# First stage of a hybrid decoder layer: keys of 1536 tokens made without the shift, which enters the scores as a bias

## What was changed

The keys now come in six chunks of 512, 256, 256, 512, 256 and 256 tokens. For the first four (1536 tokens) `h` is made without the shift: ACT and DVE write high and low part, and POOL takes no part. What the shift adds to a key is the same for all tokens; it is got as an additional column (the shift itself, in two more columns beside the core's own 256 tokens), kept as `key_bias`, multiplied by the queries in the `mixers` stage, and given to the two sigmoids of the scores as their bias. The shift is added to the 1536 tokens later (`sum_again`, `high_again`, `low_again`), for the products that follow the keys. The load of the scale rows no longer goes through three buffers but into memory that is free until the keys of the first chunk are made, the shift rows are loaded after the eleventh `x` tile (times `c` by POOL, summed by ACT), `x` has eight slots, the loads stand in another order, `c` is loaded as one row and spread by PE, and the values are made in groups of four tiles.

```diff
-A_PIECES = [(0, 0), (1, 0), (0, 1), (1, 1)] + [(u, p) for u in range(2, len(A_UNITS) + 2) for p in range(2)]
+K_PIECES = KD // 2
+PAIR = 2 * UW
+A_PIECES = [(u, p) for u in range(2, len(A_UNITS) + 2) for p in range(2)]
 SPLIT_HERE = len(A_PIECES) - 2
...
-PRODUCTS = [("k", b // 2, b, c) for c in range(NC) for b in range(WB)]
-PRODUCTS += [("v", 2 + u, u, t) for u in range(2) for t in range(NT)]
+
+
+KEYS = [(0, 512), (512, 256), (768, 256), (1024, 512), (1536, 256), (PRE_T, OWN)]
+NK = len(KEYS)
+OWN_K = NK - 1
+SHIFTED = 4
+EXTRA = 2
+V_TILES = [range(12, 16), range(0, 4), range(4, 8), range(8, 12)]
+
+PRODUCTS = [("k", b // 2, b, c) for c in range(NK) for b in range(WB)]
+PRODUCTS += [("v", 2 + u, u, t) for ts in V_TILES for u in range(2) for t in ts]
...
+TURN_IN = {first_key(1) + 2: (2, {0: 0, 2: 1, 4: 2, 6: 3}), first_key(2) + 2: (3, {k: k for k in range(KD)}),
+           first_key(3) + 3: (4, {0: 0, 2: 1, 4: 2, 6: 3}), first_key(4) + 1: (5, {0: 0, 2: 1, 4: 2, 6: 3})}
+MODULATE_AT = {n: c for n, (c, _) in TURN_IN.items()}
+
+SECOND = {5: (0, 1), 6: (2, 3), 7: (4, 5)}
+ORDER = [p for k in range(KD) for p in [(0, k)] + [(1, i) for i in SECOND.get(k, ())]] + [(1, 6), (1, 7)]
+ORDER += [(c, k) for c in range(2, NK) for k in range(KD)]
+MADE = {p: i + 1 for i, p in enumerate(ORDER)}
+
+NORMALISE_AT = {4: 3, 7: 4, 8: 5, 13: 6, 14: 7}
+SUM_SHIFT_AT = {9: (0, 1), 11: (2, 3), 12: (4, 5), 13: (6, 7)}
+SHIFT_COL_AT = first_key(3) + 3
+
+ADD_SHIFT_AT = first_key(4)
...
-        def h(part, c, k):
-
-            at, width = CHUNKS[c]
-            if c == NC - 1:
-                return (ho_hi, ho_lo)[part][:, k, HALO:HALO + OWN]
...
+        def h(part, at, width, k):
+
+            if at == PRE_T:
+                return (ho_hi, ho_lo)[part][:, k, HALO:HALO + width]
             return (hp_hi, hp_lo)[part][:, k, at:at + width]
...
+            def load_keys_piece(j):
+                if j >= 2:
+                    sp.wait_ge(k_lo_done, 2 * (j - 1))
+                sp.dma_start(w["raw"][j % 2][:].rearrange("p (u n) -> p u n", u=2),
+                             w_all[A_UNITS[0]:A_UNITS[0] + 2, :, j * PAIR:(j + 1) * PAIR].rearrange("u p n -> p u n")
+                             ).then_inc(w_loaded[j % 2], 16)
+
...
-            def load_x(c):
-
-                after(sp, turned, KD * c)
-                for t in group(c):
-                    sp.dma_start(xt[:, t % 4, :], x[t * P:(t + 1) * P, :]).then_inc(x_loaded[t % 4], 16)
-
-            def load_mod(m):
-
-                after(sp, wm_used, m - 2)
-                sp.dma_start(wm[m % 3], w_mod[(m % 2) * KD + m // 2]).then_inc(wm_loaded[m % 3], 16)
-
...
+            def load_x(t):
+
+                if t >= SLOTS_X:
+
+                    c = next(c for c in range(NK) if t - SLOTS_X in tiles(c))
+                    sp.wait_ge(turned, BANK0[c + 1])
+                if t >= NTP - 2:
+
+                    sp.wait_ge(shift_summed, t - NTP + 2 + 5)
+                sp.dma_start(xt[:, t % SLOTS_X, :], x[t * P:(t + 1) * P, :]).then_inc(x_loaded[t % SLOTS_X], 16)
+
+            def load_scale(k):
+                sp.dma_start(scale_row[k], w_mod[KD + k]).then_inc(scale_loaded[k], 16)
+
+            def load_shift(k):
+                sp.wait_ge(turned, BANK0[2 if k % 4 < 2 else 3])
+                after(sp, shift_summed, k - 3)
+                sp.dma_start(xt[:, 4 + k % 4, :], w_mod[k]).then_inc(shift_loaded[k % 4], 16)
+
+            for t in range(4):
+                load_x(t)
+            load_scale(0)
+            load_keys_piece(0)
+            load_scale(1)
+            load_keys_piece(1)
+            load_scale(2)
+            load_x(4)
+            load_x(5)
+            load_scale(3)
+            load_keys_piece(2)
+            load_scale(4)
+            load_scale(5)
+            load_keys_piece(3)
+            load_scale(6)
+            load_scale(7)
+            for t in range(6, 12):
+                load_x(t)
+            for k in range(KD):
+                load_shift(k)
+            for t in range(12, NT):
+                load_x(t)
+            load_piece(0)
...
-            def turn_x(c, k):
-                m = KD * c + k
-                if k == 0:
-                    pe.wait_ge(xhat_done, 4 * min(c, LAST_PRE) + 4)
-                after(pe, h_part, m - 3)
-                for i, t in enumerate(tiles(c)):
-                    mm = nc.tensor.transpose(turn_bank(m)[:, i * P:(i + 1) * P], xt[:, t % 4, k * P:(k + 1) * P], ident[:])
-                mm.then_inc(turned, 1)
+            def turn_x(c, j, some=None):
+
+                m = BANK0[c] + j
+                if j == 0:
+                    pair = tiles(c)[0] // 2 + (len(tiles(c)) // 2 - 1 if some is None else some)
+                    pe.wait_ge(xhat_by_act, pair + 2)
+                    after(pe, xhat_by_dve, pair)
+                if m >= 4:
+                    pe.wait_ge(low_made, LOWS_OF[m - 4])
+                ts = tiles(c) if some is None else tiles(c)[2 * some:2 * some + 2]
+                for k in range(j * ks_in_bank(c), (j + 1) * ks_in_bank(c)):
+                    for t in ts:
+                        at = k % ks_in_bank(c) * KEYS[c][1] + (t - tiles(c)[0]) * P
+                        mm = nc.tensor.transpose(turn_bank(m)[:, at:at + P], xt[:, t % SLOTS_X, k * P:(k + 1) * P], ident[:])
+                if some != 0:
+                    mm.then_inc(turned, 1)
 
...
+                            if c == OWN_K and k == 0:
+                                pe.wait_ge(extra_done, 1)
+                        if kind == "v" and k == 0 and c < SHIFTED * 3 and n == min(m for m in range(n + 1) if PRODUCTS[m][0] == "v" and PRODUCTS[m][3] // 4 == c // 4):
+                            pe.wait_ge(h_lo_again, KD * (c // 4 + 1))
                         start, stop = k == 0, k == KD - 1
...
-                            mm = three_passes(nc, acc[n % NACC][:, 0:CHUNKS[c][1]], wk(0, u)[:, k, cols], wk(1, u)[:, k, cols],
-                                              h(0, c, k), h(1, c, k), start, stop)
+                            mm = three_passes(nc, acc[n % NACC][:, 0:width], wk(0, u)[:, k, cols], wk(1, u)[:, k, cols],
+                                              h(0, at, width, k), h(1, at, width, k), start, stop)
                         else:
                             mm = three_passes(nc, acc[n % NACC][:, 0:UW], wk(0, u)[:, k, :], wk(1, u)[:, k, :],
                                               h_tile(0, c, k), h_tile(1, c, k), start, stop, weights_first=False)
                         if k == KD - 1:
                             mm.then_inc(acc_done, 1)
 
+            spread_c()
             pe.wait_ge(ident_made, 2)
-            for k in range(4):
-                turn_x(0, k)
...
+            turn_x(1, 3)
             keys = states = 0
-            for n in range(WB + 2, NPROD):
-                kind, u, b, c = PRODUCTS[n]
-                products([n], (lambda k: (TURN_IN[n], k)) if n in TURN_IN else None)
+            for n in range(WB, NPROD):
+                c, steps = TURN_IN.get(n, (0, {}))
+                products([n], lambda k: (c, steps[k]) if k in steps else None)
                 if n == GATE_END + 2:
                     residual_gate()
 
...
+            def copy_c():
+                act.wait_ge(c_spread, 1)
+                for half in range(2):
+                    nc.scalar.activation(c_row[:, half * 512:(half + 1) * 512], acc[half][:], ACT.Copy).then_inc(c_copied, 1)
+
+            def roots(pair):
+                two = slice(2 * pair, 2 * pair + 2)
+                act.wait_ge(ve_done, pair + 1)
+                nc.scalar.activation(std[:, two], ve[:, two], ACT.Sqrt).then_inc(std_done, 1)
+
+            def normalise(pair):
+                act.wait_ge(shift_done, pair + 1)
+                for t in (0, 1) if pair == 0 else (2 * pair,):
+                    nc.scalar.activation(xt[:, t % SLOTS_X, :], xt[:, t % SLOTS_X, :], ACT.Identity, scale=rstd[:, t:t + 1],
+                                         bias=shift[:, t:t + 1]).then_inc(xhat_by_act, 1)
+
...
             def modulate(c, k):
-                m = KD * c + k
+                m, bank = bank_of(c, k)
+                at, width = KEYS[c]
                 if c == 0:
-                    act.wait_ge(mod_ready, k + 1)
+                    act.wait_ge(scale_ready, k + 1)
                 act.wait_ge(turned, m + 1)
-                nc.scalar.activation(h(0, c, k), turn_bank(m)[:, 0:CHUNKS[c][1]], ACT.Identity, scale=mod[:, 1, k:k + 1],
-                                     bias=mod[:, 0, k:k + 1]).then_inc(h_hi_done, 1)
+                if c < SHIFTED:
+                    ins = nc.scalar.activation(h(0, at, width, k), bank, ACT.Copy, scale=mod[:, 1, k:k + 1])
+                else:
+                    act.wait_ge(shift_ready, 1)
+                    ins = nc.scalar.activation(h(0, at, width, k), bank, ACT.Identity, scale=mod[:, 1, k:k + 1], bias=mod[:, 0, k:k + 1])
+                ins.then_inc(h_hi_done, 1)
+
```

(185 more changed lines are left out.)

309 lines of the change are left out of this document (172 added, 137 removed).

## What the kernel has to compute

```python
mod = (c @ w_mod[l] + b_mod[l])[:, None, :]
shift, scale, gate = jnp.split(mod.astype(jnp.float32), 3, axis=-1)
h = (_standardize(x) * (1.0 + scale) + shift).astype(dt)
proj = h @ w_in[l]
...
z = jnp.einsum('bthd,bshd->bhts', qf[:, t0:t1], kf[:, :t1]) * scale
mask = jnp.arange(t1)[None, :] < (t0 + jnp.arange(SB_BLOCK))[:, None]
log_1m_beta = jnp.where(mask, -jax.nn.softplus(z), 0.0)
log_surv = lax.cumsum(log_1m_beta, axis=3, reverse=True) - log_1m_beta
a = jnp.where(mask, jnp.exp(jax.nn.log_sigmoid(z) + log_surv), 0.0)
outs.append(jnp.einsum('bhts,bshd->bthd', a, vf[:, :t1]))
```

## The kernel as it stood

| | us |
|---|---|
| time, median of 3 runs (lowest to highest) | 828.13 (827.9 to 839.57) |
| span of the profiled execution, slowest core | 826.4 |
| spans of the 8 cores | 814.9 to 826.4 |
| PE busy in that span | 751.4 (91%) |
| DVE busy | 451.7 (55%) |
| ACT busy | 318.0 (38%) |
| POOL busy | 284.2 (34%) |

### Its profile

The page is one execution under the profiler, slowest core; times in us unless marked ns, Lnnn a source line. Parts: engine busy times, 40 slices in busy tenths (PEclk is TensorE's granted clock), DMA queues, the critical chain, the costliest instruction groups (busy, mean ns, idle before and its releaser), DMA issues. The chain is left out here.

```text
span 826.4 us, 13561 instructions; the slowest of 8 cores (814.9 to 826.4 us)
## 1 busy us (share of the span) xinstructions
PE 751.4 (91%) x5472; PEld 707.7 (86%) x5472; DVE 451.7 (55%) x623; ACT 318.0 (38%) x513; POOL 284.2 (34%) x272
## 2 busy tenths in 40 slices
PE   0678798999999999999999899896899999999985
PEld 0557687999999889998899899896899999999985
DVE  4687554333433440023400299939487987888577
ACT  3215224421212121121311323244387777777432
POOL 0442022210301230011300466733467677697111
PEclk9789899999999999999999999998999999999998
DMA  8772653484523002010010457483377685782571
GB/s 266 224 237 70 221 168 88 147 246 157 201 91 116 0 1 65 1 64 1 13 52 2 175 157 202 134 227 106 118 173 201 159 222 145 181 232 80 169 233 51
DMA packets 52846, 111.53 MB, mean 135 GB/s; under 512 B 4912, under 2 KB 26416, under 8 KB 51760
## 3 DMA queue, kind: packets, MB, share of 16 engines
q1 hardware_dynamic: 38960, 90.74, 37.9%
q10 hardware_dynamic: 13824, 19.93, 7.5%
HBM read 89.68 MB, written 18.87 MB: 131 GB/s over the span
## 5 line engine op out<-in xcount | busy, mean ns | idle before, releaser
L76 POOL TENSOR_TENSOR w_lo<-w_raw,w_hi 128x1024 fp32r<-128x1024 f32 x30 | 75.7, 2524 | 193.1 <-ACT w_hi L70 193.1
L84 PE MATMUL a_acc<-w_hi,a_hp_hi 128*128 128x256 f32 x448 | 128.8, 288 | 1.3 <-DVE a_ev L595 1.3
L84 PE MATMUL a_acc<-w_hi,a_hp_lo 128*128 128x256 f32 x448 | 126.7, 283 | 0.0
L84 PE MATMUL a_acc<-w_lo,a_hp_hi 128*128 128x256 f32 x448 | 126.7, 283 | 0.0
L84 PE MATMUL a_acc<-a_hp_hi,w_hi 128*128 128x512 f32 (+1 forms) x256 | 100.8, 394 | 5.7 <-POOL a_hp_lo L706 5.7
L84 PE MATMUL a_acc<-a_hp_lo,w_hi 128*128 128x512 f32 (+1 forms) x256 | 96.8, 378 | 0.0
L84 PE MATMUL a_acc<-a_hp_hi,w_lo 128*128 128x512 f32 (+1 forms) x256 | 96.6, 377 | 0.0
L1796 POOL TENSOR_TENSOR c_hit<-c_hit,c_left 128x512 f32<-128x512 f32 (+1 forms) x64 | 75.3, 1178 | 43.8 <-DVE c_left L1667 42.2
L84 PE MATMUL b_acc<-ho_hi,w_hi 128*128 128x256 f32 (+1 forms) x256 | 75.5, 295 | 12.1 <-DVE w_lo L76 9.5
L84 PEld LDWEIGHTS a_acc<-w_hi,a_hp_hi 128*128 128x128 f32 x448 | 84.8, 189 | 1.5 <-DVE a_ev L595 1.5
L84 PEld LDWEIGHTS a_acc<-w_hi,a_hp_lo 128*128 128x128 f32 x448 | 84.7, 189 | 0.0
(11 more groups left out here) (244 smaller groups left out, 1873.2 us busy)
## 6 DMA issues: line engine op xcount, KB each, us to landing
w_raw<-in_w_all SPq DMA_DIRECT2D x66, 512.0 KB, 5.3
a_arena<-in_x SPq DMA_DIRECT2D x16, 512.0 KB, 8.1
values<-a_ev ACTq DMA_DIRECT2D x32, 256.0 KB, 2.4
b_raw<-in_w_all SPq DMA_DIRECT2D x16, 512.0 KB, 5.4
keys<-a_ev ACTq DMA_DIRECT2D x24, 256.0 KB, 3.4
a_ev<-in_w_mod SPq DMA_DIRECT2D x11, 512.0 KB, 7.8
a_arena<-in_w_mod SPq DMA_DIRECT2D x8, 512.0 KB, 5.2
k_hl<-keys SPq DMA_DIRECT2D x8, 512.0 KB, 8.5
```

The costliest lines, as they stand in the source:

```text
L76: return engine.tensor_tensor(w["lo"][unit % 2][:, cols], w["raw"][place][:], w["hi"][unit % 2][:, cols].bitcast(F32), ALU.subtract)
L84: mm = nc.tensor.matmul(out, a, b, start=start and n == 0, stop=stop and n == 2)
```

## Forecast, written ahead of the run

PE was taken to bound the kernel, except in the first stage. Keys ending 36 to 45 us earlier, less 4 to 7 given back, with later stages unchanged, took 34 us off in sum: 794 us, between 782 and 812.

## Timing with the edit

The edit cost 2.9% of the run time.

| | before | after |
|---|---|---|
| time, median, us | 828.23 | 853.24 |
| lowest to highest | 827.9 to 839.57 | 851.2 to 855.28 |
| spans of the profiled execution, us | 814.9 to 826.4 | 830.1 to 853.3 |
| mean of the eight spans | 819.4 | 838.1 |

The ratio of the times is 1.0286, with a 95% interval of 1.0248 to 1.0324: the change makes the kernel slower by 25 us. A gain of 34 us was forecast. In some executions of any of these kernels (the 839.57 us is one) the cores of one die get a lower clock and take longer: medians and ranges include them, ratios leave them out.

What follows compares the result with a forecast made beforehand.

Steps and rivals of the forecast that it cites:

- The first product at 20 us: Start of the key stage: half as much of w_mod loaded first, first product at 20 us instead of 30.98.
- The first chunk takes 26 us (from 20 to 46): First key chunk: 18 blocks of 0.52 MB land instead of 24, 34 us at 280 GB/s; ends near 46, not 66.
- Chunks two to six without idle, 70 to 73 us for 1536 tokens: Later key chunks: 288 products or 62.5 us, with turns 70 to 73; keys end at 116 to 126 us.
- The idle between chunks should go, since eight slots let loads run ahead: Between key chunks two to six: eight slots let loads run ahead, so idle goes; no separate size given.
- 4 to 7 us given back, for the bias, two more columns and some contention: Costs: 32 small fp32 bias products, two columns in the last chunk, contention from adding the shift again; 4 to 7 us.
- The strongest way to slower: 848 us, by the second making of h and by shift rows that delay the fifth chunk: Values and fifth chunk: remaking h holds up value products, shift rows delay the chunk; 848 us; slower by over 2% 0.02.

Runs made afterwards that it cites:

- the first two edits: Changed kernel with three normalisations placed earlier and the first four key products taken into memory of their own: 840.52 us, ratio 1.0134 to the kernel before.

## Review

### Why the prediction was wrong

The change makes the kernel slower by 25 us (853.24 against 828.23), and 34 us less were forecast. The main cause: the first stage starts its products 10 us earlier, and then takes 26 us more than before to make keys and values. 12.7 us are lost in the second and third chunk, where the normalisation of the next tokens stands, in the order of ACT and DVE, behind copies of finished key products ("takes") that wait for slow stores. 9.0 are lost in the fifth chunk, whose preparation waits for the sums of the shift rows, and 6.7 in the values, beside the adding of the shift. With the normalisations earlier, the first four key products in memory of their own, no shift rows and no later adding, the kernel took 827.19 us, the time of before. That kernel leaves out work that the result needs, so it shows where the time goes and not what could be had. These four things account for the slowdown. The gain of 34 us stayed away even then, as the forecast let the first chunk and those behind it run without waits, and the runs never did.

1. *The first product at 20 us.* Right: 20.9 us as a mean of the cores, 30.7 before.

2. *The first chunk takes 26 us (from 20 to 46).* Wrong: 34.4 us, the same as before (34.6). It was sized by the bytes that must land and by one sum and one scaling for each row. The loads were in time: on the slowest core DVE waited for none from 20 to 56 us (in the kernel before it had waited 7.7 us for them from 30 to 66, on core 0). What sets the pace now is a round trip: DVE sums a scale row, ACT makes the high part, DVE the low part, and only then PE has its operands. The timeline of DVE in the changed kernel shows three sums of scale rows (L694) and three low parts (L736):

```profile
31.85 1.22 DVE L694 SCALAR_TENSOR_TENSOR a_rows<-a_rows,gate 128x1024 f32<-128x1024 f32 x1
...
34.03 0.75 DVE L736 SCALAR_TENSOR_TENSOR a_hp_lo<-a_st,a_mod,a_hp_hi 128x512 fp32r<-128x512 f32 x1 [0.76 <-ACT a_hp_hi L541]
34.70 2.25 DVE L694 SCALAR_TENSOR_TENSOR a_rows<-a_rows,gate 128x1024 f32<-128x1024 f32 x1
...
38.85 0.75 DVE L736 SCALAR_TENSOR_TENSOR a_hp_lo<-a_tp,a_mod,a_hp_hi 128x512 fp32r<-128x512 f32 x1 [0.76 <-ACT a_hp_hi L541]
39.52 1.22 DVE L694 SCALAR_TENSOR_TENSOR a_rows<-a_rows,gate 128x1024 f32<-128x1024 f32 x1
...
41.69 0.75 DVE L736 SCALAR_TENSOR_TENSOR a_hp_lo<-a_tp,a_mod,a_hp_hi 128x512 fp32r<-128x512 f32 x1 [0.75 <-ACT a_hp_hi L541]
```

From one low part to the next it is 4.8 and 2.8 us here, and PE's 12 products of a k-block take 2.6 at full clock (23 took 5.00). A normalisation of two more tiles (27 to 32 us) and the scaling of the second chunk stand in between too. The gaps also cost clock: PE was busy for 1.84 us of those from 31 to 36, and from 36 to 41 its granted clock was 0.51, the level of 1.2 GHz; the mean from 20.8 to 56 us was 0.90. That this round trip, and not something else in the chunk, costs the 8 us is read from the trace; no run tested it.

3. *Chunks two to six without idle, 70 to 73 us for 1536 tokens.* Wrong: 111.6 us (91.8 before). This is the step that turns the sign, as it put the waits between chunks at nothing. Keys ended at 166.9 us as a mean of the cores (157.1 before), where 116 to 126 was forecast; the forecast's own terms end at 119. 12.7 us are lost in the 512 tokens that are now two chunks of 256. The third take waits for the store of the first key product, and with it everything behind it in ACT and DVE. On the slowest core that store left its buffer ten microseconds after its issue, and the second store was issued only then; the kernel before had issued both 8 us ahead of the third take. A chunk of 256 tokens gives PE about 11 us of products to hide such a wait, where one of 512 gave it twice as many. With the normalisations placed ahead of these takes the stretch took 47.8 instead of 53.1 us, with the first four key products taken into memory of their own 47.8, and with both 42.5, against 40.4 before. Another 9.0 us lie in the fifth chunk (22.2 against 13.2). Its scaling stands behind the normalisation of the sixth chunk's tiles, which share slots with the shift rows and are loaded only once these are summed, and the last sums stand behind a normalisation in turn. Without the rows the fifth chunk took 13.2 us, as before the change.

4. *The idle between chunks should go, since eight slots let loads run ahead.* Half right. The tiles of the third and fourth chunk were in memory when they were needed (DVE started on them at 72.91 and 89.89 us without a wait for a load), and yet PE stood still for 16.3 and 8.7 us in front of these chunks on the slowest core. Who normalises them, and behind what, was not looked at. A slot ahead helps only if the engine that uses it is free to.

5. *4 to 7 us given back, for the bias, two more columns and some contention.* Too low: 9.6 us. 6.7 of them are in the values. With the shift rows left out the values took 102.3 us, and with the later adding left out as well (and the first two edits made, which alone left them at 100.5) they took 95.4, against 93.9 before. On the slowest core DVE was busy for 52 of the 103 us, so the work fits; that its place delays the split of the value weights and the first takes is likely (PE waits 2.4 and 3.8 us for them), but not shown. 0.7 is in the core's own 256 tokens with the two more columns, and 2.2 in all that follows, where the bias is; neither was taken apart.

6. *The strongest way to slower: 848 us, by the second making of h and by shift rows that delay the fifth chunk.* Both happened, and worked out as 6.7 and 9.0 us. A time slower by over 2% had a chance of 2%, which was far too little. That the measured 853 lies near this 848 is in part luck: the largest single loss, the normalisations behind takes that are held by stores, was in neither list.

The slowest core makes it worse than the mean. The spans grow by 18.7 us as a mean, and the slowest by 27, and the held takes are one reason seen: they pass the stores' landing time on to PE. In the changed kernel PE's wait in front of the third chunk goes from 9.8 us on one core to 16.3 on another.

A page of the Trainium skill, "DMA: Bandwidth & Descriptors", section "Anatomy of one DMA — SWDGE (gpsimd) path", says that a wait on a semaphore takes place in the sequencer that issues the transfer, ahead of it. The trace agrees: SP asks for tiles 14 and 15 at 129.74 us, once the sum that starts at 128.54 is done, and no transfer of theirs is issued before.

What stays open: why the same store lands in 3 us on one core and 5 or more on another. With all loads of a core held back its stores still took 5.0 us (median of six), so its own loads aren't needed for it. They may still add to it: with them held back PE's mean wait in front of the third chunk was 10.2 us and not 13.0. Traffic of other cores was not tried as a cause. Open too are the losses that the kernel before had as well: with all four causes out, the second and third chunk took 46.7 us, and the fourth, with as many tokens, 24.2.

### What to carry to other kernels

Write down, for each engine, what stands ahead of the work that the next stage needs, and ask of every wait in that list how long it can last; a chunk half as large halves the time that covers it. If a change lets loads run ahead, move their use ahead of the waits for stores as well, issue a store before the next copy that waits for an earlier one, and keep the slots of the next tiles free of rows that another engine must finish first. A forecast from totals (bytes, busy PE) is a lower bound for a stage that runs as a chain over three engines.

### What the runs showed of the hardware

A ScalarE sigmoid over 128x512 takes longer with a bias per partition. Durations in ns, min/median/max, of the changed kernel:

```profile
L1788 ACT ACTIVATE c_hit<-c_z,z_bias x48: 676/688/717, 619.4 to 782.3; 128x512 f32<-128x512 f32 x48
L1790 ACT ACTIVATE c_z<-c_z,z_bias x48: 650/661/697, 620.0 to 782.9; 128x512 f32<-128x512 f32 x48
```

and of the kernel before:

```profile
L1574 ACT ACTIVATE c_hit<-c_z x64: 476/598/610, 594.8 to 758.8; 128x512 f32<-128x512 f32 x56, 128x384 f32<-128x384 f32 x8
L1576 ACT ACTIVATE c_z<-c_z x64: 487/596/623, 595.2 to 759.3; 128x512 f32<-128x512 f32 x56, 128x384 f32<-128x384 f32 x8
```

Between the medians that is 90 and 65 ns more each, or 7.4 us of ACT's time over 48 pairs. The Trainium skill, "ScalarE: Activation LUTs", section "What ACT_TABLE_LOAD costs", gives about 93 ns for each operand that is a pointer per partition; the trace agrees for the first form, and shows less for the second, which writes to the bank that it reads.

Stores of 256 KB (128 rows of 2 KB) from the same line landed in a median of 2.9 us on core 0 at 132 to 150 us and of 5.9 on core 6 at 50 to 80 us of one execution. A buffer ring that is freed by stores to HBM should be sized for the slow case.
